# A float32 decoder step on eight cores: the first 30 microseconds reordered

**Trace summary.** The page is one execution under the profiler, slowest core; times in us unless marked ns, Lnnn a source line. Parts: engine busy times, 40 slices in busy tenths (PEclk is TensorE's granted clock), DMA queues, the critical chain, the costliest instruction groups (busy, mean ns, idle before and its releaser), DMA issues.

```text
span 562.7 us, 7194 instructions; the slowest of 8 cores (554.0 to 562.7 us)
## 1 busy us (share of the span) xinstructions
PE 522.7 (93%) x2686; PEld 434.0 (77%) x2686; DVE 461.7 (82%) x544; ACT 390.7 (69%) x438; POOL 155.2 (28%) x95
## 2 busy tenths in 40 slices
PE   3799999999999999989699999889999999998995
PEld 3588788888898989877478887667778877877774
DVE  2567899898988888888779978997779869977864
ACT  5657467576676767585478788658997688667762
POOL 1201201011110202047715245534383033211320
PEclk9799999999999999999899999999999999999998
DMA  8995434434352616378988999999999999999950
GB/s 194 301 334 206 145 114 150 121 142 154 108 179 85 198 65 217 121 213 293 285 281 249 322 330 303 346 338 332 321 339 328 343 337 323 321 340 335 331 184 37
DMA packets 21522, 135.96 MB, mean 242 GB/s; under 512 B 3024, under 2 KB 3792, under 8 KB 6128
## 3 DMA queue, kind: packets, MB, share of 16 engines
q1 hardware_dynamic: 19440, 129.00, 69.6%
q0 software_dynamic: 2048, 6.51, 4.0%
HBM read 132.72 MB, written 2.79 MB: 241 GB/s over the span
## 4 chain that ended last, share of the span: by engine, by line
PE 50%; issue 19%; DVE 9%; ACT 9%; POOL 8%; DMA 2%; SPq 0%; ACTq 0%; POOLq 0%; DVEq 0%
PE ps L560 39%; POOL arena L457 4%; ACT w_hi L928 4%; DVE w_lo L1187 4%; DMA feat_sb<-feat 2%; POOL arena L545 2%; PE ps L675 2%; PE ps L638 2%; ACT h L928 1%; PE ps L666 1%; DVE arena L1352 1%; DVE h L1187 1%; PE ps L694 1%; DVE arena L1322 1%; PE ps L697 1%
## 5 line engine op out<-in xcount | busy, mean ns | idle before, releaser
L1187 DVE TENSOR_TENSOR w_lo<-w_raw,w_hi 128x2048 fp32r<-128x2048 f32 (+1 forms) x83 | 196.9, 2379 | 36.7 <-ACT w_hi L928 36.1
L560 PE MATMUL ps<-w_hi,h 128*128 128x512 f32 (+1 forms) x656 | 197.8, 375 | 9.5 <-DVE h L1443 8.9
L928 ACT ACTIVATE w_hi<-w_raw 128x2048 fp32r<-128x2048 f32 (+1 forms) x91 | 172.3, 1901 | 29.1 <-DMA w_raw<-w_blocks 20.7
L560 PEld LDWEIGHTS ps<-w_hi,h 128*128 128x128 f32 x656 | 120.2, 189 | 35.6 <-DVE h L1443 12.6
L560 PE MATMUL ps<-h,w_hi 128*128 128x512 f32 x384 | 122.3, 400 | 3.6 <-DVE h L1201 3.6
L560 PE MATMUL ps<-w_lo,h 128*128 128x512 f32 (+1 forms) x328 | 121.6, 371 | 0.0
L560 PEld LDWEIGHTS ps<-h,w_hi 128*128 128x128 f32 x384 | 72.1, 191 | 18.1 <-issue 3.8
L560 PE MATMUL ps<-h,w_lo 128*128 128x512 f32 x192 | 75.8, 395 | 0.0
L457 POOL TENSOR_TENSOR arena<-arena 128x512 f32<-128x512 f32 x16 | 40.8, 2549 | 108.1 <-ACT arena L1113 108.1
L560 PEld LDWEIGHTS ps<-w_lo,h 128*128 128x128 f32 x328 | 62.2, 190 | 9.9
L560 PE MATMUL ps<-h 128*128 128x512 f32 x264 | 66.7, 399 | 0.5 <-DVE h L1187 0.5
(11 more groups left out here) (200 smaller groups left out, 692.6 us busy)
## 6 DMA issues: line engine op xcount, KB each, us to landing
w_raw<-w_blocks SPq DMA_DIRECT2D x112, 1024.0 KB, 12.7
arena<-w_blocks SPq DMA_DIRECT2D x7, 1024.0 KB, 7.3
arena<-hstate POOLq DMA_DIRECT2D x8, 256.0 KB, 3.2
st_out<-arena POOLq DMA_DIRECT2D x8, 256.0 KB, 3.1
arena<-x_in SPq DMA_DIRECT2D x3, 512.0 KB, 6.7
w_raw<-w_blocks SPq DMA_DIRECT2D x2, 512.0 KB, 12.6
arena<-vg POOLq DMA_DIRECT2D x1, 1024.0 KB, 16.9
x<-x_in SPq DMA_DIRECT2D x1, 512.0 KB, 9.3
```

The costliest lines, as they stand in the source:

```text
L560: mm = pe.matmul(out, left[a], right[b], start=first and n == 0, stop=last and n == 2)
L928: nc.scalar.activation(high(b)[:, cols], raw(b)[:, cols], ACT.Copy).then_inc(hi_done, 1)
L1187: nc.vector.tensor_tensor(low(b)[:, cols], raw(b)[:, cols], high(b)[:, cols].bitcast(F32), ALU.subtract).then_inc(lo_done, 1)
```

**Timings so far.**

- time, median of 3 runs: 566.26 us (565.74 to 566.58)
- span of the profiled execution, slowest core (core 1): 562.7 us
- that span under the median of the runs: 3.6 us (no time of its own is told beside its span)
- spans of the eight cores: 554.0 to 562.7 us
- PE busy: 522.7 us, 93%
- DVE busy: 461.7 us, 82%
- ACT busy: 390.7 us, 69%
- POOL busy: 155.2 us, 28%
- read from HBM, mean rate: 132.72 MB, 241 GB/s

**Reference program.**

```python
h = rmsnorm(x, p['norm_mix_g'][i])
proj = h @ w_in                      # 1024 x 6176: z, x/B/C, dt
z = proj[..., :D_INNER]
xbc = proj[..., D_INNER:D_INNER + SSD_CONV_DIM]
dt_raw = proj[..., D_INNER + SSD_CONV_DIM:]
conv = conv_b + xbc_ext[:, 0:l] * conv_w[0]   # + 3 more taps
xbc_act = jax.nn.silu(conv)
dt = jax.nn.softplus(dt_raw + dt_bias)
# then the chunked scan, y * silu(z), grouped rmsnorm, @ w_out, the MLPs and the gated mixer
```

**Patch.** Six edits, all in the beginning:

- SyncE loads the feature table ahead of the last token chunk, and block 1 right behind the second half of block 0, ahead of the six constants.
- VectorE makes `fold` as its first instruction.
- ScalarE and VectorE make the first feature tile ahead of their halves of `prepare(0)`.
- `HI_PLACE` is 5: ScalarE makes the high part of the second half of block 0 one feature tile later.
- TensorE runs seven matmuls of `ones` against `ones` ahead of the last transpose, into the bank that this transpose then overwrites.
- Unit 0 is a function of its own, `first_unit`. Its low x high products of k = 4 to 7, which need GpSimd's low part, come last, behind the early step products; the products with the high part of the second half need only ScalarE's.

```diff
--- before.py
+++ after.py
@@ -45,7 +45,8 @@
 
 
 DT_EARLY = 3
-HI_PLACE = 4
+HI_PLACE = 5
+PE_WARM = 7
 HB = 2048
 RAWS = 7
 BUFS = 3
@@ -405,16 +406,18 @@
         def _(sp):
             for c in range(NC):
                 dst = x[:, :] if c == NC - 1 else x_early[:, c, :]
+                if c == NC - 1:
+                    sp.dma_start(feat[:, :], feat_in).then_inc(feat_landed, 16)
                 sp.dma_start(dst, x_in[c * CH:(c + 1) * CH, :]).then_inc(x_landed[c], 16)
 
             sp.dma_start(raw(0)[:, 0:HB // 2], w_in_blocks[0, :, 0:HB // 2]).then_inc(w_landed[0], 16)
-            sp.dma_start(feat[:, :], feat_in).then_inc(feat_landed, 16)
             sp.dma_start(w_dt[:, :, :], w_dt_in).then_inc(dtw_landed, 16)
             sp.dma_start(raw(0)[:, HB // 2:], w_in_blocks[0, :, HB // 2:]).then_inc(first_landed, 16)
+            sp.dma_start(raw(1), w_in_blocks[1]).then_inc(w_landed[1], 16)
             for dst, src in ((mask[:, :], mask_in), (tokmask[:, 0, :], tokmask_in), (sel[:, 0, :], sel_in), (cstate[:, :, :, :], cstate_in),
                              (rows[:, 0, :], rows_in[0].partition_broadcast(P)), (cnext[:, :, :, :], cnext_in)):
                 sp.dma_start(dst, src).then_inc(const_landed, 16)
-            for b in range(1, BLOCKS):
+            for b in range(2, BLOCKS):
                 slot, before = raw_slot(b)
                 if before is not None:
                     sp.wait_ge(hi_done, before + 1)
@@ -571,6 +574,11 @@
             for c in range(NC):
                 pe.wait_ge(xn_done, c + 1)
                 for k in range(KT):
+                    if c == NC - 1 and k == KT - 1:
+
+                        pe.wait_ge(made, 3)
+                        for _ in range(PE_WARM):
+                            pe.matmul(ps[:, k, c * CH:(c + 1) * CH], ones[:, :], ones[:, :], start=True, stop=True)
                     mm = pe.transpose(ps[:, k, c * CH:(c + 1) * CH], x_early[:, c, k * P:(k + 1) * P], ident[:, :])
                     if c == NC - 1:
                         mm.then_inc(xt_done, 1)
@@ -612,6 +620,28 @@
                                    start=True, stop=True)
                 mm.then_inc(tri_mm, 1)
 
+            def first_unit():
+
+                block_ready(0)
+                w_hi0, w_lo0 = weights(0, KT)
+                out = ps[:, unit_bank(0, 0), :]
+                for k in range(KT):
+                    if k == KT // 2:
+                        pe.wait_ge(first_done, 1)
+                    pe.wait_ge(h_lo_done, k + 1)
+                    pe.matmul(out, w_hi0[:, k, 0:P], h_hi[:, k, :], start=k == 0, stop=False)
+                    pe.matmul(out, w_hi0[:, k, 0:P], h_lo[:, k, :], start=False, stop=False)
+                    if k < KT // 2:
+                        pe.matmul(out, w_lo0[:, k, 0:P], h_hi[:, k, :], start=False, stop=False)
+
+                pe.wait_ge(wdt_lo_done, 1)
+                pe.wait_ge(cleared, 1)
+                step_products(0, DT_EARLY)
+                pe.wait_ge(first_done, 2)
+                for k in range(KT // 2, KT):
+                    mm = pe.matmul(out, w_lo0[:, k, 0:P], h_hi[:, k, :], start=False, stop=k == KT - 1)
+                mm.then_inc(unit_done, 1)
+
             def project(g, i):
 
                 u, bank = 5 * g + i, unit_bank(g, i)
@@ -621,14 +651,6 @@
                 w = weights(b, KT)
                 hs = (h_hi, h_lo)
                 for k in range(KT):
-                    if u == 0:
-                        pe.wait_ge(h_lo_done, k + 1)
-                        if k == KT // 2:
-
-                            pe.wait_ge(wdt_lo_done, 1)
-                            pe.wait_ge(cleared, 1)
-                            step_products(0, DT_EARLY)
-                            pe.wait_ge(first_done, 2)
                     if i == 4:
                         mm = three(ps[:, bank, 0:GD], [p[:, k, MAIN:TS] for p in hs], [p[:, k, :] for p in w],
                                    k == 0, k == KT - 1)
@@ -757,7 +779,10 @@
 
             for g in range(GROUPS):
                 for i in range(5):
-                    project(g, i)
+                    if g == 0 and i == 0:
+                        first_unit()
+                    else:
+                        project(g, i)
                     if g == 0:
                         if i == 0:
                             step_products(DT_EARLY, KT).then_inc(dt_mm, 1)
@@ -940,9 +965,10 @@
                 act_e.wait_ge(ss_done, c + 1)
                 nc.scalar.activation(root[:, c:c + 1], ss[:, c:c + 1], ACT.Sqrt, bias=eps[:, 0:1], scale=1.0 / D)\
                   .then_inc(root_done, 1)
-            prepare(0)
             act_e.wait_ge(feat_landed, 16)
             for k in range(KT):
+                if k == 1:
+                    prepare(0)
                 if k == HI_PLACE:
                     act_e.wait_ge(first_landed, 16)
                     nc.scalar.activation(high(0)[:, HB // 2:], raw(0)[:, HB // 2:], ACT.Copy).then_inc(first_done, 1)
@@ -1188,23 +1214,24 @@
                                             ALU.subtract).then_inc(lo_done, 1)
                 split[0] = max(split[0], end + 1)
 
+            dve.wait_ge(selected, 1)
+            nc.vector.tensor_tensor(fold[:, 0, :], ident[0:2 * HEADS, 0:HEADS], ident[0:2 * HEADS, HEADS:2 * HEADS], ALU.add)\
+              .then_inc(fold_done, 1)
             for c in range(NC):
                 dve.wait_ge(root_done, c + 1)
                 nc.vector.reciprocal(rstd[:, c:c + 1], root[:, c:c + 1]).then_inc(rstd_done, 1)
                 dve.wait_ge(rstd_done, c + 1)
                 nc.vector.tensor_scalar(x_early[:, c, :], x[:, :] if c == NC - 1 else x_early[:, c, :], rstd[:, c:c + 1],
                                         None, ALU.mult).then_inc(xn_done, 1)
-            prepare(0)
             dve.wait_ge(feat_landed, 16)
             for k in range(KT):
+                if k == 1:
+                    prepare(0)
                 dve.wait_ge(h_hi_done, k + 1)
                 nc.vector.scalar_tensor_tensor(out=h_lo[:, k, :], in0=ps[:, k, :], scalar=feat[:, F_GAIN + k:F_GAIN + k + 1],
                                                in1=h_hi[:, k, :].bitcast(F32), op0=ALU.mult, op1=ALU.subtract)\
                   .then_inc(h_lo_done, 1)
             prepare(2)
-            dve.wait_ge(selected, 1)
-            nc.vector.tensor_tensor(fold[:, 0, :], ident[0:2 * HEADS, 0:HEADS], ident[0:2 * HEADS, HEADS:2 * HEADS], ALU.add)\
-              .then_inc(fold_done, 1)
 
             dve.wait_ge(const_landed, 96)
             taps_of = feat[:, F_CONV:F_CONV + 160].rearrange("p (t k) -> p t k", k=TAPS + 1)[:, :, 0:TAPS - 1]
```

**Predicted.** The slowest core was taken to bound the kernel, its late beginning carried to an end paced by the weight stream. Half-clock and `fold` gains cut the slowest span from 562.7 to 560.4: 566.26 − 2.3 = 564.0 us, range 562.4 to 566.0.

**After the run.** The edit hardly moved the run time (-0.48%).

| | before | changed |
|---|---|---|
| median of 7 runs each | 566.26 us | 562.89 us |
| ratio, 95% interval | | 0.9952 (0.9929 to 0.9974) |
| the same comparison later, 26 and 8 runs | 564.52 us | 561.57 us |
| ratio, 95% interval | | 0.9951 (0.9932 to 0.9971) |
| span of the profiled execution | 562.7 us (core 1) | 559.5 us (core 5) |

The kernel became faster by 0.48%, 2.7 us of 566, with an interval from 1.5 to 4.0 us; 2.3 us and 564.0 us were forecast. The medians of the first comparison lie 3.4 us apart. Executions in which a whole die ran at a lower clock, and some per cent longer, are left out of every ratio and mean in this document.

What follows compares the result with a forecast made beforehand.

Steps and rivals of the forecast that it cites:

- The sum: Whole kernel: slowest span falls from 562.7 to 560.4 us on core 5, a gain of 2.3, giving 564.0 us.
- fourth rival: Whole kernel: the slow core in timed runs has both losses, as core 3, 3.5 us to gain; 562.6 us; chance 0.08.
- The chain ahead of unit 1: Beginning: last chunk arrives at 12.0, `prepare(0)` halves end by 17.6, last low tile 22.4, unit 1 starts 27.4 us.
- `time_steps` and ScalarE's copy: Behind block 2: ScalarE's step-row copy is late next and releases `time_steps`, 29.7 us on core 1, 30.15 on core 3.
- Fillers, price 0: TensorE ahead of unit 0: seven matmuls cost 2.1 us at full clock, between 15.4 and 17.5, where it would wait anyway.
- third rival: Ahead of unit 0: fillers at half clock take 4.3 us, first projection at 19.9 or later; 567.0 us; chance 0.07.
- first rival: Between fillers and first projection: TensorE's clock falls all the same, gain only 1.1 us; 565.2 us; chance 0.15.
- Fold and the second half clock: Ahead of `time_steps`: `fold` first frees it from block 2; core 3 gains 2.0 us plus 1.5 of half clock.
- How the slowest core was chosen: Whole kernel: core 5 gains 1.0 us, from 561.4 to 560.4, and would then be the slowest core.
- The order of unit 0, price 0: Unit 0: same matmuls in another order, 22 left behind the last tile, 5.0 us; the gain is not here.
- The weight stream as a swallower: End of the program: an earlier start only makes ScalarE wait longer for weight blocks; time stays 566.2 us; chance 0.14.
- The rule on transposes: TensorE's clock: by the skill's rule transposes give nothing, 565.2 us; by the row, transposes and fillers together keep it, 564.0.

Runs made afterwards that it cites:

- second profile: The changed kernel run and profiled once more, nothing altered, beside its rivals on the same chip: ratio 0.9951 to the kernel before.
- `fold` late: The changed kernel with `fold` made behind the low part of block 2 again: ratio 0.9997 to the kernel before.
- the run with 5 us more work: The changed kernel with 24 more matmuls of `ones` against `ones` ahead of `time_steps`: ratio 1.0055 to the kernel before.
- two edits: The kernel before with only `fold` made first and the seven fillers added: ratio 0.9970 to the kernel before.

**Where the prediction was right and where it was not, point by point.**

**The sum.** The sign, the size and the path were right: the beginning got shorter by the half clock and by `fold`, and the end moved with it. How near the number came is partly luck, as the last scans and the slowest core below show. By the prediction's own bands the median of 562.89 lies between its forecast (562.9 to 565.1) and its fourth rival (562.6), in which the slow cores are those with both losses; with the ratio, which puts the gain at 2.7, it is 563.5.

**The chain ahead of unit 1.** Last chunk squared at 12.0 forecast, 11.56 on the slowest core; last low tile 22.4, measured 22.25; first projection 17.6, measured 17.61; unit 1 27.4, measured 27.43; `time_steps` at 29.3 where TensorE is the bound, measured 29.34. Core 5 is close to the average here: over the cores the low tile ends at 22.50, unit 1 starts at 27.69 and `time_steps` at 29.61. As a statement on all cores it was too good: the last low tile ends between 21.69 and 23.17 and unit 1 starts between 26.88 and 28.45, and the last chunk is squared anywhere from 11.16 to 12.66. The run with the old loads has the same spread, 26.38 to 28.31, so it isn't the feature table's.

**`time_steps` and ScalarE's copy.** The prediction had `time_steps` at 29.3 to 30.2 on all cores, released by the copy of the step rows, which it put at 29.7 on core 1 and 30.15 on core 3. That step missed. It starts between 28.80 and 30.35, and no idle time is shown ahead of it on any core of the first profile: TensorE itself is the bound, and only on core 2 does the copy end at the same moment. Block 2 did land as before, its high part starts at 26.01 on average against 25.98; the copy behind it was simply not the last to come. It is on one core of the second profile.

**Fillers, price 0.** Right for seven at the full clock: 1.73 us, where 2.1 were forecast, in a hole that ended at 17.6. On core 4 of the changed kernel the fillers and the last transpose were done before the low half of block 0 was, though unit 0 starts at 18.34. On core 0, where part of them ran at a slower pace (2.28 us for seven), and on core 3 they were not, and there they cost 0.2 and 0.7 us. The third rival, fillers at half clock that delay unit 0, is what core 3 did, at 3.07 us for seven and a start at 19.22. It stayed with that one core and did not decide.

**The first rival**, the clock that falls all the same, happened on one core of eight in each profile of the changed kernel, but not where the rival had it, between the fillers and the first projection. It fell earlier, between 15 and 16 on core 3 and between 14 and 15 on core 7 of the second profile, with 1.38 and 1.53 us of waiting among the transposes ahead of it, and it was back at full, or within 0.1 us of it, when the products came.

**Fold and the second half clock** were priced for core 3 only, 2.0 + 1.5 us, and the sum was led by core 5, where `fold` hardly counts. The runs show the reverse weight. With `fold` late the entire gain is gone; `fold` alone brings 1.65 us of mean start and 1.12 of the mean core, the fillers alone 0.4 and nothing. That core 3's idle time cost it a second stretch at half clock, 1.5 us, was right: the clock is down there between 33 and 37. The mechanism was in the text, and the term of the sum that was mis-sized is this one: 1.0 us by core 5's own gain was the measure, where the mean over the cores is 2.0 and the latest core's start gains 4.8 (258.33 to 253.53).

**How the slowest core was chosen.** Core 5 as the slowest at 560.4 was near (559.5), but for a thin reason: from the last `scan_3` on, the cores differ by up to 8 us in one execution, and whichever draws the long stretch sets the time. That 2.3 forecast and 2.7 measured lie so close is luck as far as it rests on this choice. The gain of the time has two parts. On the chip of the second comparison the mean core gained 1.6 us and the slowest 3.0 (2.1 to 3.8); the spans of single cores scatter with a standard deviation of 1.8 us there, where it was 2.7 before. About half of the gain is the narrower spread; that it comes from fewer cores starting late is likely, not shown.

**The order of unit 0, price 0.** The count of 22 matmuls behind the last tile was right, 5.0 forecast and 5.19 measured. The step that failed is that the same matmuls in another order were given no price. In the old order the early step products run while VectorE still makes tiles, and fewer matmuls remain behind the last one. The difference is 0.3 us, 4.92 against 5.19, so the edit cost about that.

**The loads, price about 0** on the way to the end: the mean `scan_3` is the same within 0.1 us, and the ratios, 0.9967 and 0.9952, can't tell them apart. **The weight stream as a swallower** fell by the run with 5 us more work.

**The rule on transposes.** The prediction weighed a statement of the Trainium skill ("TensorE: Matmul & The Clock Gate", Part 4: PE-mode transpose), that transposes don't count as busy in the same way, against ten transposes in a microsecond on core 1. Without fillers four of eight cores fell between 16 and 21, with 1.79 to 2.70 us of idle time ahead of unit 0; with them one fell, earlier. That fits idle time as what the fillers cure; it doesn't tell how much a transpose counts. The rows show transposes alone reaching the faster pace, by their number in a microsecond: the clock column reads 1.00 in both windows of the earlier trace rows, the slow one too.

**What to carry to other kernels.**

Before an engine is made faster ahead of a join, look at what else the join waits for: the fillers alone won 1.5 us and handed back 1.1 of it in front of and behind the wait for a 0.2 us instruction that another engine had queued behind a weight block. A small result that needs no late input belongs at the front of its engine's queue. Where a program runs on several cores and the slowest counts, compare the same instruction's start on every core: it shows on which cores a loss sits. But it is one execution. Here the mean start gave two edits the whole gain where the times gave them two thirds, so a verdict needs the spans of many executions on one chip.

**What the runs showed of the hardware that I had not expected.**

An idle stretch can cost twice. Idle stretches between 1.2 and 3.7 us on TensorE stood ahead of its falls to 1.2 GHz, on some cores and not on others in one execution: six of eight before, four without fillers, five with fillers alone. The length alone doesn't decide: core 4 before kept the full clock through 3.08 us, and core 4 with fold late fell behind 1.22. With the fillers alone core 4 waited 3.14 us ahead of `time_steps`. In the changed kernel 225.1 us lie between the start of unit 1 and the last `scan_3` on average; from 26.39 that gives 251.5, and core 4 came at 256.17, 4.7 us later.

The stretch from the last `scan_3` to the end, in which ScalarE waits for the weight stream, took 304.2 us on average in the kernel before, between 300.0 and 307.9 by core. Over all fourteen profiles the average lies between 302.9 and 305.3, with the mean `scan_3` anywhere from 251.9 to 258.2. Why the cores differ by 8 us in it, which is more than the whole change, stays open.
